# Two-layer hybrid decoder step: router, low-rank, gating and final-row matmuls laid out anew

## The edit

Router logits: the 20 weight columns of each channel tile are padded to 32 with zeros, and channel tile k writes output rows 32*(k%4) to 32*(k%4)+31, so that four strips hold partial sums; a matmul with a constant 0/1 matrix ("fold") adds the strips while it turns the logits to token rows. The logits of output tiles 4 and 5 are now issued together, and so are those of tiles 6 and 7. Final rows: the matmuls with the identity become transposes. Gating sums: twelve one-column matmuls write twelve columns, which VectorE adds, instead of accumulating into three. Low-rank products: for each output tile, the decay product (partitions 0 to 63) and the learning-rate product (64 to 127) are issued one after the other, two output tiles ahead and two later; the scan of the decay logarithms on VectorE is moved from after tile 7 to after tile 9.

```diff
           ("eye64", 64), ("own_batch", 8), ("tri", 128), ("first", 20), ("same_query", 32),
-          ("own_head", 4), ("head_rows", 16)]
+          ("own_head", 4), ("head_rows", 16), ("fold", 20)]
...
         params = sb("params", [P, NPARAM])
-        router = sb("router_sb", [P, 2, KT, 20])
+        router = sb("router_sb", [P, 2, KT, 32])
         small = sb("small", [P, 380])
...
         s_root, s_rstd = take(NE * T, T), take(NE * T + T, T)
-        logits_ch = s_root[0:20, :]
+        logits_ch = s_root
         gates_ch = s_rstd[0:16, :]
...
-            def logits(k):
-                mm = eng.matmul(ps[0:20, first[3], 0:T], router[:, layer, k, :], xt[:, k, :], start=(k == 0), stop=(k == KT - 1))
-                if k == KT - 1:
+            def logits(ks):
+
+                for k in ks:
+                    o = 32 * (k % 4)
+                    mm = eng.matmul(ps[o:o + 32, first[3], 0:T], router[:, layer, k, :], xt[:, k, :], start=(k < 4), stop=(k >= 4))
+                if ks[-1] == KT - 1:
                     mm.then_inc(S("logits"), 1)
...
                     turn_tokens(0, n, range(HT))
-                for k in range(HT):
-                    logits(k)
+                logits(range(HT))
             elif i == HT + 1:
                 eng.wait_ge(taken, HT + 1)
-                logits(HT)
                 bias = params[0:20, PCOL[f"router_b{layer}"][0]:][:, 0:1]
...
                 eng.wait_ge(taken, HT + 2)
-                logits(HT + 1)
+                logits((HT, HT + 1))
                 eng.wait_ge(S("tok_low"), 6 * layer + 3)
...
                     turn_tokens(1, n, (2,))
-                logits(HT + 2)
                 eng.wait_ge(taken, KT)
-                logits(HT + 3)
+                logits((HT + 2, HT + 3))
                 for n in range(3):
...
             for i, (a, b) in enumerate(TOKEN_TILES):
-                mm = eng.transpose(ps[0:b - a, second[0], 20 * i:20 * i + 20], logits_ch[:, a:b], ident[0:20, 0:20])
+                mm = eng.matmul(ps[0:b - a, second[0], 20 * i:20 * i + 20], logits_ch[:, a:b], const("fold"), start=True, stop=True)
             mm.then_inc(S("logits_tok"), 1)
...
             eng.wait_ge(S("logits"), layer + 1)
-            eng.activation(logits_ch, ps[0:20, first[3], 0:T], ACT.Copy).then_inc(S("logits_sb"), 1)
+            eng.activation(logits_ch, ps[:, first[3], 0:T], ACT.Copy).then_inc(S("logits_sb"), 1)
             eng.wait_ge(S("states_stored"), 32)
...
                 mm = eng.matmul(ps[0:b - a, FINAL_BANK[i][n], P * k:P * k + P], xt[:, HT * n + k, a:b], ident, start=(k == 0),
-                                stop=(stop and k == HT - 1), skip_group_check=True)
+                                stop=(stop and k == HT - 1), is_transpose=True, skip_group_check=True)
             return mm
...
-            def decay():
-                for j in range(HT):
-                    eng.wait_ge(S("lora_done"), j + 1)
-                    eng.activation(s1[:, j, :], ps[:, 4 + j, 0:T], ACT.Sigmoid, bias=par("decay_w0", j)).then_inc(S("decay_sig"), 1)
-
-            def iclr():
-                for j in range(HT):
-                    eng.wait_ge(S("lora_done"), HT + j + 1)
-                    eng.activation(s4[:, j, :], ps[:, 4 + j, 0:T], ACT.Sigmoid, bias=par("iclr_a0", j)).then_inc(S("iclr_made"), 1)
+            def lora_out(js):
+                for j in js:
+                    eng.wait_ge(S("lora_done"), 2 * j + 2)
+                    bank = 4 + 2 * (j % 2)
+                    eng.activation(s1[:, j, :], ps[:, bank, 0:T], ACT.Sigmoid, bias=par("decay_w0", j)).then_inc(S("decay_sig"), 1)
+                    eng.activation(s4[:, j, :], ps[:, bank + 1, 0:T], ACT.Sigmoid, bias=par("iclr_a0", j)).then_inc(S("iclr_made"), 1)
...
                 elif n == 7:
-                    decay()
+                    lora_out((0, 1))
                 elif n == 9:
-                    iclr()
+                    lora_out((2, 3))
                 elif n == 10:
...
                 eng.tensor_scalar(roots[:, 0:24], ps[:, 5, 0:24], 1e-24, None, ALU.max)
-                eng.tensor_scalar(roots[:, 24:27], ps[:, 5, 24:27], 1.0 / 512, 1e-6, ALU.mult, ALU.add).then_inc(S("mix0_vector"), 1)
+                next_reads(eng, eng.tensor_reduce(roots[:, 24:27], ps[:, 5, 24:36].rearrange("p (i j) -> p i j", i=3), AX, ALU.add))
+                eng.tensor_scalar(roots[:, 24:27], roots[:, 24:27], 1.0 / 512, 1e-6, ALU.mult, ALU.add).then_inc(S("mix0_vector"), 1)
...
                     gate_masks()
-                elif n == 7:
+                elif n == 9:
                     log_run()
-                elif n == 8:
                     log_prev()
...
-            def decay_lora():
+            def lora_pair(js):
+
                 eng.wait_ge(S("lora_in"), 1)
+                eng.wait_ge(S("shift_mixed"), 1)
                 eng.wait_ge(S("mix0_vector"), MIX0_VECTOR["sgu_centred"])
-                for j in range(HT):
-                    eng.matmul(ps[:, 4 + j, 0:T], lora[0:64, 0, P * j:P * j + P], xs[0:64, 12, :], start=True, stop=True).then_inc(S("lora_done"), 1)
-
-            def iclr_lora():
-                eng.wait_ge(S("shift_mixed"), 1)
-                for j in range(HT):
-                    eng.wait_ge(S("decay_sig"), j + 1)
-                    eng.matmul(ps[:, 4 + j, 0:T], lora[64:128, 0, P * j:P * j + P], xs[64:128, 12, :], start=True, stop=True).then_inc(S("lora_done"), 1)
+                for j in js:
+                    if j >= 2:
+                        eng.wait_ge(S("decay_sig"), j - 1)
+                        eng.wait_ge(S("iclr_made"), j - 1)
+                    for n, o in enumerate((0, 64)):
+                        mm = eng.matmul(ps[:, 4 + 2 * (j % 2) + n, 0:T], lora[o:o + 64, 0, P * j:P * j + P], xs[o:o + 64, 12, :], start=True, stop=True)
+                        mm.then_inc(S("lora_done"), 1)
...
                     for j in range(HT):
-                        mm = eng.matmul(ps[:, 5, 24 + i:25 + i], sq_gv[:, j, a:a + P], ones[:, 0:1], start=(j == 0), stop=(j == HT - 1))
+                        at = 24 + HT * i + j
+                        mm = eng.matmul(ps[:, 5, at:at + 1], sq_gv[:, j, a:a + P], ones[:, 0:1], start=True, stop=True)
                 mm.then_inc(S("prep_sums"), 1)
...
                 elif n == 6:
-                    decay_lora()
+                    lora_pair((0, 1))
                 elif n == 8:
-                    iclr_lora()
+                    lora_pair((2, 3))
                 elif n == 11:
...
             rows, at = router[:, :, :, :].rearrange("p l k n -> p (l k) n"), PCOL["norm_ffn0"][0]
-            eng.tensor_tensor(rows, rows, params[:, at:at + 2 * KT].unsqueeze(2).broadcast_to((P, 2 * KT, 20)), ALU.mult).then_inc(S("router_scaled"), 1)
+            eng.tensor_tensor(rows, rows, params[:, at:at + 2 * KT].unsqueeze(2).broadcast_to((P, 2 * KT, 32)), ALU.mult).then_inc(S("router_scaled"), 1)
             eng.wait_ge(S("vn_made"), HT)
...
     put("own_head", ((r % 32) // 8)[:, None] == np.arange(4)[None])
+    put("fold", (r % 32)[:, None] == np.arange(20)[None])
     put("head_rows", ((r // 64)[:, None] + 2 * ((np.arange(16) // 4) % 2)[None]) == (np.arange(16) % 4)[None])
...
     a["final_w"] = g["norm_final"].reshape(1, D)
-    a["router"] = np.stack([stack(np.concatenate([g["router_group_w"][l], g["router_expert_w"][l]], 1)) for l in range(2)], 1)
+    a["router"] = np.stack([stack(np.concatenate([g["router_group_w"][l], g["router_expert_w"][l], np.zeros((D, 12), np.float32)], 1)) for l in range(2)], 1)
     a["shift0"] = g["state_shift"][0].T.reshape(A_TILES, P, NB).transpose(1, 0, 2)
```

## The program it belongs to

```python
# layer 0 mixer: RWKV-7 side, two low-rank products of width 64
w_log = -softplus(-(decay_w0 + tanh(wd) @ decay_up)) - 0.5
a = sigmoid(iclr_a0 + ad @ iclr_up)
# layer 0 mixer: gMLP side, the gating input is normalised over its 512 channels
var = mean(square(vf - mu), -1)
vn = (vf - mu) * rsqrt(var + NORM_EPS) * sgu_norm_g + sgu_norm_b
# each layer: router of the experts, 4 group logits and 16 expert logits per token
pg = softmax(t @ router_group_w + router_group_b)
le = t @ router_expert_w + router_expert_b
# ... top group, top 2 experts in it, gates; gated SiLU experts; sum
# end
y = rmsnorm(x, norm_final)
```

## Where the time went without the edit

| what | value |
|---|---|
| median of 3 runs | 1065.29 us (1063.14 to 1070.32) |
| span of the profiled execution | 1069.1 us |
| PE busy | 1038.7 us (97% of the span) |
| VectorE busy | 816.1 us (76%) |
| ScalarE busy | 640.6 us (60%) |
| chain that ended last, by engine | PE 85%, VectorE 8%, ScalarE 3%, DMA 2% |

### One profiled run, no edit

How to read it: one execution, slowest core, us unless ns; L and a number is a source line. 1 busy time by engine, 2 the same in 40 slices (tenths; PEclk the granted TensorE clock), 3 DMA queues, 4 the chain that set the end, 5 groups by cost and what they waited for, 6 DMA issues and landing times.

```text
span 1069.1 us, 17507 instructions
## 1 busy us (share of the span) xinstructions
PE 1038.7 (97%) x7349; PEld 876.2 (82%) x7349; DVE 816.1 (76%) x932; ACT 640.6 (60%) x664; POOL 18.8 (2%) x23
## 2 busy tenths in 40 slices
PE   9999989999999999999999999999999999999995
PEld 8899889887688888888887887788688888888884
DVE  7648554565878999998996667684878999998983
ACT  6546223614677777767776343355677777767664
POOL 0000000000000000000000400000000000000000
PEclk9989999699999999999999999999999999999998
DMA  9332100117198999999985788827198999999951
GB/s 371 135 114 87 41 4 4 45 40 314 37 359 318 378 350 370 357 374 357 363 316 221 294 349 331 324 81 275 50 351 327 376 351 375 349 377 359 368 197 52
DMA packets 40323, 271.05 MB, mean 254 GB/s; under 512 B 5056, under 2 KB 5520, under 8 KB 9520
## 3 DMA queue, kind: packets, MB, share of 16 engines
q1 hardware_dynamic: 39616, 267.11, 65.7%
q0 software_dynamic: 624, 2.76, 0.7%
HBM read 265.78 MB, written 4.07 MB: 252 GB/s over the span
## 4 chain that ended last, share of the span: by engine, by line
PE 85%; DVE 8%; ACT 3%; DMA 2%; issue 1%; SPq 1%; ACTq 0%; DVEq 0%
PE ps L925 11%; PE ps L927 11%; PE ps L926 11%; PE ps L959 5%; PE ps L961 5%; PE ps L960 5%; PE ps L352 3%; PE ps L353 3%; PE ps L354 3%; PE ps L1855 3%; DMA raw<-in_stream 2%; PE ps L971 1%; PE ps L938 1%; DVE w_lo L346 1%; PE ps L972 1%
## 5 line engine op out<-in xcount | busy, mean ns | idle before, releaser
L346 DVE TENSOR_TENSOR w_lo<-raw,w_hi 128x2048 fp32r<-128x2048 f32 x74 | 171.1, 2315 | 34.1 <-ACT w_hi L336 34.1
L336 ACT ACTIVATE w_hi<-raw 128x2048 fp32r<-128x2048 f32 x74 | 141.6, 1914 | 61.9 <-PE ps L927 25.8
L346 DVE TENSOR_TENSOR lo_more<-raw_more,hi_more 128x2048 fp32r<-128x2048 f32 x48 | 109.9, 2289 | 17.9 <-ACT hi_more L336 17.9
L346 DVE TENSOR_TENSOR lo_more<-raw,hi_more 128x2048 fp32r<-128x2048 f32 x48 | 109.9, 2290 | 12.3 <-ACT hi_more L336 12.3
L346 DVE TENSOR_TENSOR w_lo<-raw_more,w_hi 128x2048 fp32r<-128x2048 f32 x47 | 107.6, 2290 | 14.7 <-ACT w_hi L336 14.6
L336 ACT ACTIVATE hi_more<-raw 128x2048 fp32r<-128x2048 f32 x48 | 91.9, 1915 | 25.6 <-PE ps L927 25.6
L336 ACT ACTIVATE w_hi<-raw_more 128x2048 fp32r<-128x2048 f32 x47 | 90.1, 1917 | 16.2 <-PE ps L961 16.2
L336 ACT ACTIVATE hi_more<-raw_more 128x2048 fp32r<-128x2048 f32 x48 | 91.9, 1914 | 11.0 <-PE ps L961 9.6
L352 PE MATMUL ps<-h_hi,w_hi 128*128 128x320 f32 x272 | 87.6, 322 | 1.2 <-DVE arena L2583 1.1
L354 PE MATMUL ps<-h_hi,w_lo 128*128 128x320 f32 x272 | 85.0, 312 | 0.0
L353 PE MATMUL ps<-h_lo,w_hi 128*128 128x320 f32 x272 | 85.0, 312 | 0.0
(11 more groups left out here) (539 smaller groups left out, 2412.0 us busy)
## 6 DMA issues: line engine op xcount, KB each, us to landing
raw<-in_stream SPq DMA_DIRECT2D x125, 1024.0 KB, 5.5
raw_more<-in_stream SPq DMA_DIRECT2D x96, 1024.0 KB, 5.8
arena<-in_k_near SPq DMA_DIRECT2D x6, 1024.0 KB, 9.7
arena<-in_v_near SPq DMA_DIRECT2D x5, 1024.0 KB, 6.3
arena<-in_k_far SPq DMA_DIRECT2D x6, 512.0 KB, 8.1
kv_spare<-in_v_near SPq DMA_DIRECT2D x3, 1024.0 KB, 8.1
arena<-in_v_far SPq DMA_DIRECT2D x5, 512.0 KB, 5.5
kv_spare<-in_k_near SPq DMA_DIRECT2D x2, 1024.0 KB, 12.8
```

Source lines behind the costliest of these rows:

```text
L336: eng.activation(hi_slot(W_SLOT[c]), raw_chunk(c), ACT.Copy).then_inc(S("w_hi_made"), 1)
L346: eng.tensor_tensor(lo_slot(W_SLOT[c]), raw_chunk(c), hi_slot(W_SLOT[c]), ALU.subtract).then_inc(S("w_lo_made"), 1)
```

## Timing with the edit

Run time went down by 1.0%.

The changed kernel took 1057.06 us (median of 6 runs, 1052.44 to 1060.46) and the kernel before 1067.2 us beside it (6 runs, 1063.14 to 1070.32): a ratio of 0.9895, 95% interval 0.9871 to 0.9918. The profiled execution of the changed kernel has a span of 1050.6 us, that of before 1069.1 us. The first lies at the lower end of its kernel's runs, the second near the upper end of its own, so the 18.5 us between them have to be taken apart before they are used.

What follows compares the result with a forecast made beforehand. TensorE was taken to bound the kernel wherever the change acts. Terms of 4.6, 1.8, 0 and 2.3 us sum to 8.7; less 1.2 for lost overlap, 7.5 us off 1065.3 gives 1057.8 us, range 1052.5 to 1063.5.

Steps and rivals of the forecast that it cites:

- Router logits: Router of both layers: strips overlap, a set of four falls from 2.26 to about 0.8 us; 4.6 us gained in all.
- Final rows: End of the kernel: transposes leave one record, identity matmuls two; 5.6 us become 2.8, of which 2.3 count.
- Gating sums: Layer 0 mixer: 24 records take 5.07 us because the granted clock is 0.50; no gain counted, unless the clock's fall shifts.
- Low-rank products: Layer 0 mixer: four tiles take 2.39 us, the other four the same; alternating row halves save 2.2 us, 1.8 counted.
- lost to VectorE later: Layer 0 mixer: VectorE later carries the chain, so 1.8 us are counted of the 2.2 us saved.
- the halves coming in turn: Layer 0 mixer: low-rank products issued in turn on the two row halves should take about half their time.
- the slack that was forecast behind it: Final rows, second group: only about 0.5 us of slack behind it before the wait for the last hidden rows' split.
- lost overlap: Whole kernel: an allowance of 1.2 us taken off the 8.7 us sum, leaving 7.5 us.

## Afterwards

### Why the prediction was right

The prediction was 1057.8 us against 1065.3; measured were 1057.06 against 1067.2, a ratio of 0.9895 (0.9871 to 0.9918). The main cause is TensorE work taken off the chain of waits in three places, by products that run side by side and by transposes in place of identity matmuls: 9.1 us by the stages of the two traces, 4.8 in the router logits, 2.55 in the final rows and 1.8 in the low-rank products. Time goes with the mean granted clock of an execution, 0.87 us for 0.001 of it. At equal clock, that is with this taken out, the whole change is worth 9.8 ± 0.5 us.

The mechanism was forecast rightly. That the time came within 0.8 us of the forecast is partly luck: the gain was put at 7.5 us and is 10.1 between the medians, while the kernel before measured 1.9 us more than the 1065.3 from which the 7.5 were taken.

- Router logits, forecast 4.6 us from strips that run side by side: right in mechanism and size. Four products of 20 or 32 output rows took 2.26 us one after the other and take 0.68 in four strips. The router stretch fell from 19.04 to 16.64 us in each layer, 4.8 in all. With all products in one strip, and only the copy and the fold narrowed with them, the four took 2.27 us again and the kernel 1064.46 us, 6.0 ± 0.6 us more at equal clock. Its two router stretches are 5.3 us longer than with strips; the rest isn't accounted for. The 5.3 is more than 4.8 because the last pair, issued together, waits about 0.5 us for the last residual tile, with strips or without; in the kernel before, the first of the two filled that time.
- The page "TensorEngine Tiling (Array Packing)" of the Trainium skill, section "Theoretical Speedup", states a gain of up to four times where a small dimension of the product is 32 or less. The trace agrees: 2.26 / 0.68 = 3.3.
- Low-rank products, forecast 2.2 us with 0.4 lost to VectorE later: the net is right, the two terms aren't. The eight products went from 2.39 + 2.35 = 4.74 to 1.35 + 1.61 = 2.96 us, 1.78 less and not half: a group with both halves takes 1.35 and not 1.2, and in the second group the second pair waits for the activations that free its PSUM banks. Nothing was lost later: from the gating spread to the end of the state recurrence it takes 112.79 us before and 112.76 after. With the old low-rank code put back the kernel took 1059.77 us, 2.0 ± 0.6 more at equal clock.
- The forecast counted on the halves coming in turn, and that isn't needed. With the two products of one half next to each other a group took the same 1.35 us; with only one half in a group it took 2.39 and 2.35.
- Gating sums, forecast nothing, since the halved clock alone explained their 5.07 us: right, and for that reason. At the full clock 24 records take 2.68 us without accumulating and the first twelve accumulating ones 1.3 us; 250 ns is the shortest with and without. In another execution of the same changed kernel, at half the clock, they took 5.05 us, as the accumulating ones did before (5.07). With the accumulation put back the kernel stayed within 0.1 ± 0.7 us at equal clock.
- Final rows, forecast 2.3 of 2.8 us: measured 2.55. A transpose leaves one record of 109 ns (1.31 us for 12), the identity matmul two of 112 (2.68 us for 24). The first group gave all its 1.37 us, the third its 0.6. The second had hidden the split of the last hidden rows: it gave only 0.5 us, the slack that was forecast behind it, and TensorE now waits 0.5 us there. With identity matmuls the old lengths came back, 3.0 ± 0.6 us at equal clock.
- The 1.2 us that the sum left aside for lost overlap were not lost: 8.7 us of terms were forecast, 9.1 read in the stages.

The two profiled executions differ by 18.5 us, and about half of this isn't the change. In that of the kernel before TensorE's clock stood at 1.2 GHz, half its full level, for 10 us from 66 us, amid the one- and two-column products, and for 17 us from 195.5 us, after a wait for VectorE; in that of the changed kernel for about 3.5 us near either place. A repeat of the changed kernel showed the long stretches, too. The 0.87 us for 0.001 of the mean granted clock are from 92 executions of seven kernels, and the mean clock of the kernel before (0.9862) and of the changed one (0.9866) is the same within the scatter. What decides how long a stretch lasts in one execution stays open. So do 1.0 us between the two routers; they arise at the start of layer 1, at a weight transfer and not at changed work, and another kernel with the changed kernel's work in that stretch took 0.75 us longer there than the changed one.

### What to carry to other kernels

Products with few output rows or a short contraction can share TensorE's array if they write different strips of output rows or read different halves of the partitions: look in the trace for sets of them in series on the chain, and let a group hold all strips or both halves. Before work that covers a wait is shortened, measure by how much it outlasts that wait, since no more than this is gained. Where two profiles differ by more than the changed lines do, compare the granted clock stretch by stretch, and judge by several executions at equal clock.

### What the runs showed of the hardware

TensorE ran the two row halves side by side even where program order put both products of one half ahead of both of the other. A product alone takes 2.39 / 4 = 0.6 us, so with starts strictly in program order this order would take three slots, 1.8 us; it took 1.35, as the alternating order did. The page "TensorE: Matmul & The Clock Gate" of the Trainium skill, section "Part 3: Packing small matmuls — row/col tiling", says that matmuls start and end strictly in program order; the lengths of these groups don't fit that, and the measurement decides. The trace doesn't name the halves, but the first group's eight records start two by two, the first two at 40.44 and 40.46 us; with one half alone the first two start 0.34 us apart and the later ones 0.27.

The kernel with identity matmuls for the final rows, whose work is that of the changed one until 26 us before the end, had a low mean clock (0.984 or less) in 8 of 10 runs, the changed kernel in 3 of 10. The kernel before, beside the former on the same chip, had it in 9 of 25, so the chip alone doesn't explain this, and the cause isn't shown. Small sets of runs can thus differ in the median by several us that don't belong to the edit: 1064.31 against 1057.06 us, of which 3.0 ± 0.6 do.
